# Post-norm tiles on VectorE alone, and squares summed by one-column matmuls

## The chip, the cores and the metric

The kernel runs on one core of one Trainium2 chip. The metric is the device time of one execution in microseconds (us). Before the change the median of three runs is 1139.57 us (1137.53 to 1139.72). PE is TensorE, PEld its weight load, DVE is VectorE, ACT is ScalarE, POOL is GpSimd and SP issues the weight transfers.

## The reference

One inference step of a two-layer encoder on 256 prompt frames and 64 sample frames, 320 rows in all, with a model width of 1024. Layer 0 mixes by attention, layer 1 by an mLSTM. Around each mixer and each channel mixer stand two RMS norms:

```
def rmsnorm(x, g):
    xf = x.astype(jnp.float32)
    y = xf * lax.rsqrt(jnp.mean(xf * xf, axis=-1, keepdims=True) + EPS)
    return (y * g.astype(jnp.float32)).astype(x.dtype)
...
        h = rmsnorm(x, prm['ln_mix_pre'][i])
...
        x = x + rmsnorm(mix, prm['ln_mix_post'][i])
        cst = None if conv_state is None else conv_state[i]
        f, cs = conv_ffn(rmsnorm(x, prm['ln_ffn_pre'][i]), ...)
        x = x + rmsnorm(f, prm['ln_ffn_post'][i])
        x = x + jax.nn.sigmoid(x @ prm['w_ple_gate'][i]) * (pe[i] @ prm['w_ple'][i])
```

So there are eight norms, in this order in each layer: mixpre, mixpost, ffnpre, ffnpost.

## The kernel before

Activations are held transposed: `xT`, `mix`, `sqb`, `hH`, `hL` are eight tiles of 128 features by 320 rows. Every projection is done in units: a weight block of 128x1024 (`raw`) is split by ACT into a high part `wh` (`hi`, L1151) and by DVE into a low part `wl` (`lo`, L1433), and each of its eight 128x128 pieces is used by three matmuls of 320 columns (high by high, low by high, high by low). The inputs are split too: `hH`, `hL` before the mixers and the FFN, `hidden_hi`, `hidden_lo` (`OH`, `OL`) before the gate. A ring of four weight buffers (R = 4) and the banks 0 to 3 are shared by all units. Each engine has one queue, written out by hand; semaphores join them.

A norm needs the row sums of squares. ACT writes the squares of a tile into `sqb`. POOL (DVE in mixpre0) adds tiles 1 to 6 one after the other to tile 0 (`add_squares`, L403). `stats` (L698) then has PE sum tile 0 and tile 7 over the partitions: `sqb` is the weight operand, a single column of ones is the moving one, three matmuls for a tile (one for each block of rows), six in all. DVE scales the sums (`ms`, L1442), POOL raises them to the power -0.5 (`rcol`, L512), DVE makes three diagonal matrices of them (L1447) and PE spreads them over all partitions by three matmuls with a matrix of ones (`spread_rms`, L706), into bank 5.

A **post-norm** (mixpost, ffnpost) multiplies each of the eight tiles of `mix` by that row factor and adds it to `xT`. DVE does tiles 0, 1, 3, 5 and 7 (L1465, L1467, straight from bank 5) and POOL tiles 2, 4 and 6 (L554, L556). POOL does not read banks here: `spread_post` has PE repeat the three spreading matmuls into bank 7, and ACT copies them into `rstd2` (L1163). Between its pairs DVE also writes the low part of the next input tile (`hL`, L1437, or `hidden_lo`, L1910) as soon as ACT has written the high part (L1155 or L1386), and one or three weight splits.

The projection behind a post-norm starts before all tiles are there: `ahead` (L671 on) takes three units at once (two for the recurrent input), tile by tile. For a tile it does two matmuls of each unit with the high part (L680), then one of each with the low part (L683): nine matmuls in ffnpre and in the gate, six in mixpre1. It waits for the high and for the low part of each tile. The **pre-norms** ffnpre and mixpre1 are summed in the meantime, since their row factor is only applied when results are read: POOL adds the squares while `ahead` runs, and `stats` follows `ahead`. mixpre1 comes behind the gate stage of layer 0, in which DVE and ACT finish `xT` tile by tile.

Of the kernel before, what the change touches and what calls it, by code (L numbers as in the profile page):

```python
# [15 lines left out]
ACT = mybir.ActivationFunctionType  # L16
# [5 lines left out]
P = 128  # L22
# [133 lines left out]

POOL_TILES = [2, 4, 6]
VECTOR_TILES = [j for j in range(KT) if j not in POOL_TILES]

# [6 lines left out]
def encoder_step(nc, I, O):  # L166
    ctx = ExitStack()
    with ctx:
        def sb(name, shape, dt=F32):
            return ctx.enter_context(nc.sbuf_tensor(name, shape, dt))  # L170
# [3 lines left out]
        def sem(name):  # L174

            if name not in made:
                made[name] = ctx.enter_context(nc.semaphore(name))

            return made[name]
# [108 lines left out]
        rstd = sb("rstd", [P, T])  # L288
        rstd2 = sb("rstd2", [P, T])
        PC = sb("PC", [P, 2, P])  # L290
# [100 lines left out]
        def x_added(eng, stage, j):  # L391

            name, mine = ("x_pool", POOL_TILES) if j in POOL_TILES else ("x_vector", VECTOR_TILES)
            eng.wait_ge(sem(name), len(mine) * (NORMS[stage] // 2) + mine.index(j) + 1)

        def add_squares(eng, ops, stage):

            for j in range(1, KT - 1):
                k = (KT - 2) * NORMS[stage] + j
                eng.wait_ge(sem("sq"), 8 * NORMS[stage] + j + 1)  # L400
                if j > 1:
                    eng.wait_ge(sem("sq_added"), k - 1)
                ops.tensor_tensor(sqb[:, 0, :], sqb[:, 0, :], sqb[:, j, :], ALU.add).then_inc(sem("sq_added"), 1)  # L403
# [68 lines left out]
        def _(pool):  # L472
# [74 lines left out]

            def post_pool(stage):

                inverse_rms(stage)  # L550
                pool.wait_ge(sem("rms_copied"), NORMS[stage] // 2 + 1)
                for i, j in enumerate(POOL_TILES):
                    k = len(POOL_TILES) * (NORMS[stage] // 2) + i + 1
                    g.tensor_tensor(mix[:, j, :], mix[:, j, :], rstd2[:], ALU.mult).then_inc(sem("post_pool"), 1)  # L554
                    pool.wait_ge(sem("post_pool"), k)
                    g.tensor_tensor(xT[:, j, :], xT[:, j, :], mix[:, j, :], ALU.add).then_inc(sem("x_pool"), 1)  # L556

            for l in range(2):
# [32 lines left out]
                else:  # L591
                    add_squares(pool, g, "mixpre1")
                    inverse_rms("mixpre1")
# [30 lines left out]
                add_squares(pool, g, f"mixpost{l}")  # L624
                post_pool(f"mixpost{l}")
                pool.wait_ge(st, 16 * n_st[0])
                pool.sem_inc(sem("scratch_out"), 1)
                add_squares(pool, g, f"ffnpre{l}")
                inverse_rms(f"ffnpre{l}")

# [12 lines left out]
                add_squares(pool, g, f"ffnpost{l}")  # L643
                post_pool(f"ffnpost{l}")
                pool.wait_ge(st, 16 * n_st[0])
# [3 lines left out]
        def _(pe):  # L649
# [20 lines left out]

            def ahead(us, gs, rh, rl, hi_wait, lo_wait):  # L671

                for k in range(8):
                    hi_wait(k)
                    for u, gi in zip(us, gs):
                        if k == 0:
                            bank_free(pe, gi)
                            pe.wait_ge(lo_ready, u + 1)
                        for w in (wh, wl):
                            mmul(gbank(gi)[:, 0:T], w[:, u % R, k * P:(k + 1) * P], rh[:, k, :], start=w is wh and k == 0, stop=False)  # L680
                    lo_wait(k)
                    for u, gi in zip(us, gs):
                        m = mmul(gbank(gi)[:, 0:T], wh[:, u % R, k * P:(k + 1) * P], rl[:, k, :], start=False, stop=k == 7)  # L683
                        if k == 7:
                            m.then_inc(unit_used, 1)
# [4 lines left out]
            def stats(stage):  # L690

                for j in (0, KT - 1):
                    if j:
                        pe.wait_ge(sem("sq"), 8 * NORMS[stage] + KT)
                    else:
                        pe.wait_ge(sem("sq_added"), (KT - 2) * (NORMS[stage] + 1))
                    for t, c in enumerate((0, P, T - P)):
                        m = mmul(bank[4][:, t:t + 1], sqb[:, j, c:c + P], ones[:, 0:1], start=j == 0 and t == 0, stop=j > 0,  # L698
                                 skip_group_check=True)
                m.then_inc(sem("sq_sum"), 1)  # L700

            def spread_rms(stage, b=5, signal="rms_rows"):
# [4 lines left out]
                m.then_inc(sem(signal), 1)  # L707

            def spread_post(stage):

                spread_rms(stage)
                spread_rms(stage, 7, "rms_again")

# [222 lines left out]
            def input_recurrent():  # L936
                for e in recurrent_events():
                    name, a = e[0], e[1:]
                    if name == "unit":
                        if a[0] == 0:  # L940
                            ahead([UNITS["in1"], UNITS["in1"] + 1], [gid("in1", 0), gid("in1", 1)], hH, hL, *prenorm_waits("mixpre1"))
                        elif a[0] > 1:
                            in_unit(1, a[0], rms_at("mixpre1", 7) if a[0] == 2 else None)
                    elif name == "half":
                        in_unit(1, a[0], ks=range(4 * a[1], 4 * a[1] + 4))
                    elif name == "stats":
                        stats("mixpre1")
                    elif name == "narrow":
# [103 lines left out]
            for l in range(2):  # L1052
# [8 lines left out]
                for i in range(3 if l == 0 else 2, 8):  # L1061
# [3 lines left out]
                stats(f"mixpost{l}")  # L1065
                spread_post(f"mixpost{l}")

                u0, g0 = UNITS[f"up{l}"], gid(f"up{l}", 0)
                ahead(range(u0, u0 + AHEAD), range(g0, g0 + AHEAD), hH, hL,
                      *prenorm_waits(f"ffnpre{l}"))  # L1070
                stats(f"ffnpre{l}")
                bank_free(pe, g0 + 3)
# [21 lines left out]
                for i in range(8):  # L1094
                    if i == 3:
                        spread_post(f"ffnpost{l}")
                    gi = gid(f"ple{l}", i)
                    bank_free(pe, gi)
                    u = UNITS[f"ple{l}"] + i // 4
                    pe.wait_ge(lo_ready, u + 1)  # L1100
                    out = gbank(gi)[:, 0:T]
                    for k in range(2):
                        c = k * 512 + (i % 4) * P
                        a, b = wh[:, u % R, c:c + P], wl[:, u % R, c:c + P]
                        mmul(out, a, peH[:, 2 * l + k, :], start=k == 0, stop=False)
                        mmul(out, a, peL[:, 2 * l + k, :], start=False, stop=False)
                        m = mmul(out, b, peH[:, 2 * l + k, :], start=False, stop=k == 1)
                    m.then_inc(unit_used if i % 4 == 3 else done(gi), 1)
# [25 lines left out]
        def _(act):  # L1134
# [17 lines left out]

            def prenorm(l, j, col, between=None):

                A(hH[:, j, :], xT[:, j, :], ACT.Copy, scale=NC[:, l, col + j:col + j + 1]).then_inc(sem("h_hi"), 1)  # L1155
                if between:
                    between()
                A(sqb[:, j, :], xT[:, j, :], ACT.Square).then_inc(sem("sq"), 1)

            def rms_for_pool(stage):  # L1160

                act.wait_ge(sem("rms_again"), NORMS[stage] // 2 + 1)
                A(rstd2[:], bank[7][:, 0:T], ACT.Copy).then_inc(sem("rms_copied"), 1)  # L1163

# [162 lines left out]
            for l in range(2):  # L1327
# [11 lines left out]
                for j in range(KT):  # L1339
                    x_added(act, f"mixpost{l}", j)  # L1340
                    prenorm(l, j, 80, (lambda: rms_for_pool(f"mixpost{l}")) if j == 0 else None)

# [45 lines left out]
                for i in range(3):  # L1388
                    ple_copy(i)
                rms_for_pool(f"ffnpost{l}")  # L1390
                ple_copy(3)
# [30 lines left out]
        def _(dve):  # L1422
# [32 lines left out]
            def postnorm(stage, low, between):  # L1455

                rms_diagonal(stage)
                if 0 in between:
                    lo(between[0])  # L1460
                dve.wait_ge(sem("rms_rows"), NORMS[stage] + 1)
                k0 = len(VECTOR_TILES) * (NORMS[stage] // 2)
                lows = 0
                for i, j in enumerate(VECTOR_TILES):
                    V.tensor_tensor(mix[:, j, :], mix[:, j, :], bank[5][:, 0:T], ALU.mult).then_inc(sem("post_vector"), 1)  # L1465
                    dve.wait_ge(sem("post_vector"), k0 + i + 1)
                    V.tensor_tensor(xT[:, j, :], xT[:, j, :], mix[:, j, :], ALU.add).then_inc(sem("x_vector"), 1)  # L1467
                    if i + 1 in between:
                        lo(between[i + 1])
                    while i and lows < j:  # L1470
                        low(lows)
                        lows += 1
                low(7)
# [481 lines left out]
```

## Time and profile before

| | |
|---|---|
| median of three runs | 1139.57 us |
| profiled execution, its own time | 1137.24 us |
| its span | 1135.4 us |
| granted TensorE clock, mean | 0.986 |
| PE busy | 1101.6 us (97%) |
| DVE busy | 689.1 us (61%) |
| ACT busy | 540.8 us (48%) |
| POOL busy | 258.1 us (23%) |

The span is the time from the first to the last instruction of the profiled execution. A row of a timeline gives the start and the length of an instruction, or of a merged run of equal ones (x3), and in brackets the idle time before it and what ended it.
### The profile page before, as it was taken

Reading aid. Unit: us, or ns where it says so; the run is one execution under the profiler, and the core shown is the slowest. Engines: PE = TensorE matmul, PEld = TensorE weight load, DVE = VectorE, ACT = ScalarE, POOL = GpSimd, SP = SyncE. Lnnn points to the kernel's source line nnn. Section 1 sums busy time; section 2 is a strip of 40 time slices with the busy share of each in tenths; the row PEclk is TensorE's granted clock in tenths of the full one; section 3 lists DMA queues with packets and bytes.
Section 4 is the critical chain, followed back from the end, with each engine's and each line's share of the span. In section 5 each row is a group of like instructions: output and inputs, shape, how many; then the busy total and the mean of one; then the engine's idle time right before and its main releaser. Section 6 shows DMA issues by size and latency. Waiting matters only on the chain.

```text
span 1135.4 us, 20638 instructions
## 1 busy us (share of the span) xinstructions
PE 1101.6 (97%) x7433; PEld 1056.6 (93%) x7433; DVE 689.1 (61%) x1274; ACT 540.8 (48%) x932; POOL 258.1 (23%) x386
## 2 busy tenths in 40 slices
PE   9699998999999999999999999989999999999998
PEld 8679898999999999999989767989999999999997
DVE  5577637777777753336867466377777777533364
ACT  5155644555555543334635444445555555433343
POOL 5400045222333311002212001352222222110020
PEclk9899998999999999999999999989999999999999
DMA  8523251555555555543554312715555555555541
GB/s 205 162 74 93 76 148 57 164 159 159 150 149 151 153 151 150 150 149 115 139 155 114 93 56 75 149 57 151 166 163 148 148 148 148 149 151 150 152 126 47
DMA packets 281543, 150.40 MB, mean 132 GB/s; under 512 B 5528, under 2 KB 278112, under 8 KB 281488
## 3 DMA queue, kind: packets, MB, share of 16 engines
q1 hardware_dynamic: 278832, 144.20, 44.5%
q0 software_dynamic: 2512, 5.40, 2.1%
q8 instruction: 38, 0.62, 0.2%
q14 instruction: 17, 0.14, 0.0%
q10 hardware_dynamic: 144, 0.05, 0.0%
HBM read 145.54 MB, written 4.08 MB: 132 GB/s over the span
## 4 chain that ended last, share of the span: by engine, by line
PE 90%; DVE 5%; ACT 2%; POOL 1%; issue 1%; DMA 0%; ACTq 0%; DVEq 0%; POOLq 0%
PE bank L656 26%; PE bank L658 25%; PE bank L657 25%; PE bank L680 2%; PE bank L683 1%; PE bank L1020 1%; DVE hL L1437 1%; ACT wh L1151 1%; DVE wl L1433 1%; PE bank L698 1%; PE bank L1034 1%; PE bank L720 1%; DVE xT L1467 1%; DVE hidden_lo L1910 1%; PE bank L706 1%
## 5 line engine op out<-in xcount | busy, mean ns | idle before, releaser
L1433 DVE TENSOR_TENSOR wl<-raw,wh 128x1024 fp32r<-128x1024 f32 x270 | 333.8, 1237 | 253.7 <-ACT wh L1151 251.8
L656 PE MATMUL bank<-hH,wh 128*128 128x320 f32 x1280 | 402.8, 315 | 0.5 <-ACT Vaug L1305 0.5
L657 PE MATMUL bank<-hL,wh 128*128 128x320 f32 x1280 | 397.5, 311 | 0.0
L658 PE MATMUL bank<-hH,wl 128*128 128x320 f32 x1280 | 397.3, 310 | 0.0
L1151 ACT ACTIVATE wh<-raw 128x1024 fp32r<-128x1024 f32 x270 | 284.5, 1055 | 210.8 <-PE bank L658 195.7
L656 PEld LDWEIGHTS bank<-hH,wh 128*128 128x128 f32 x1280 | 241.9, 189 | 5.8 <-issue 3.3
L657 PEld LDWEIGHTS bank<-hL,wh 128*128 128x128 f32 x1280 | 242.0, 189 | 0.1
L658 PEld LDWEIGHTS bank<-hH,wl 128*128 128x128 f32 x1280 | 241.8, 189 | 0.0
L656 PE MATMUL bank<-hidden_hi,wh 128*128 128x320 f32 x720 | 224.5, 312 | 2.5 <-issue 1.2
L658 PE MATMUL bank<-hidden_hi,wl 128*128 128x320 f32 x720 | 223.4, 310 | 0.0
L657 PE MATMUL bank<-hidden_lo,wh 128*128 128x320 f32 x720 | 223.4, 310 | 0.0
L656 PEld LDWEIGHTS bank<-hidden_hi,wh 128*128 128x128 f32 x720 | 135.8, 189 | 3.4 <-issue 1.4
L657 PEld LDWEIGHTS bank<-hidden_lo,wh 128*128 128x128 f32 x720 | 135.8, 189 | 0.0
L658 PEld LDWEIGHTS bank<-hidden_hi,wl 128*128 128x128 f32 x720 | 135.7, 188 | 0.0
L635 POOL TENSOR_TENSOR fb<-cv,us 128x256 f32<-128x256 f32 x64 | 44.3, 692 | 313.9 <-DVE us L1890 198.4
L403 POOL TENSOR_TENSOR sqb<-sqb 128x320 f32<-128x320 f32 x42 | 43.5, 1036 | 203.4 <-ACT sqb L1374 146.0
L1359 ACT ACTIVATE cv<-cv 128x322 f32<-128x322 f32 x64 | 30.4, 474 | 100.8 <-DVE cv L1885 100.8
L1885 DVE SCALAR_TENSOR_TENSOR cv<-gp,PC,cv 128x322 f32<-128x322 f32 x128 | 70.6, 551 | 7.7
L1363 ACT ACTIVATE hidden_hi<-fb 128x320 f32 (+1 forms) x64 | 30.2, 472 | 79.3 <-POOL cs L639 79.3
L639 POOL COPY cs<-gp 128x4 f32 x64 | 62.9, 983 | 0.0
L1894 DVE TENSOR_TENSOR hidden_lo<-fb,hidden_hi 128x320 f32 (+1 forms) x64 | 31.4, 490 | 44.2 <-ACT hidden_hi L1363 44.2
L1356 ACT ACTIVATE cv<-gp,PC 128x322 f32<-128x322 f32 x64 | 42.1, 659 | 22.6 <-DVE gp L1877 21.1
(372 smaller groups left out, 1116.5 us busy)
## 6 DMA issues: line engine op xcount, KB each, us to landing
raw<-in_w_ffn_up SPq DMA_DIRECT2D x128, 512.0 KB, 4.1
raw<-in_w_ffn_down SPq DMA_DIRECT2D x64, 512.0 KB, 3.9
raw<-in_w_rec_in SPq DMA_DIRECT2D x24, 512.0 KB, 3.9
raw<-in_w_att_in SPq DMA_DIRECT2D x18, 512.0 KB, 5.0
raw<-in_w_ple_gate SPq DMA_DIRECT2D x16, 512.0 KB, 4.0
raw<-in_w_att_out SPq DMA_DIRECT2D x8, 512.0 KB, 3.9
raw<-in_w_rec_out SPq DMA_DIRECT2D x8, 512.0 KB, 3.9
raw<-in_w_ple SPq DMA_DIRECT2D x4, 512.0 KB, 3.5
```

Of the source, the lines that this page charges most:

```text
L403: ops.tensor_tensor(sqb[:, 0, :], sqb[:, 0, :], sqb[:, j, :], ALU.add).then_inc(sem("sq_added"), 1)
L635: g.tensor_tensor(fb[:, s, 0:TP], cv[:, s, 0:TP], us[:, s, 0:TP], ALU.mult)
L639: g.tensor_copy(dst, tail).then_inc(sem(f"f{l}"), 1)
L656: mmul(out, a, rh[:, k, :], start=first, stop=False)
L657: mmul(out, a, rl[:, k, :], start=False, stop=False)
L658: m = mmul(out, b, rh[:, k, :], start=False, stop=last)
L1151: A(wh[:, u % R, :], raw[:, u % R, :], ACT.Copy).then_inc(hi_ready, 1)
L1356: A(cv[:, s, :], gp[:, s, 2:T + 4], ACT.Identity, scale=PC[:, l, bass.ds(j + 64, 1)], bias=PC[:, l, bass.ds(j + 96, 1)]).then_inc(sem(f"cv ...
L1359: A(cv[:, s, :], cv[:, s, :], ACT.Gelu_apprx_tanh).then_inc(sem(f"gelu{l}"), 1)
L1433: V.tensor_tensor(wl[:, u % R, :], raw[:, u % R, :], wh[:, u % R, :].bitcast(F32), ALU.subtract).then_inc(lo_ready, 1)
L1885: V.scalar_tensor_tensor(out=cv[:, s, :], in0=gp[:, s, tap:tap + T + 2], scalar=PC[:, l, bass.ds(j + 32 * tap, 1)], in1=cv[:, s, :], op0=A ...
L1894: V.tensor_tensor(FL[:, bass.ds(j, 1), :].rearrange("p a t -> p (a t)"), fb[:, s, :], FH[:, bass.ds(j, 1), :].rearrange("p a t -> p (a t)" ...
```

## The change

GpSimd loses its share of the post-norms: all eight tiles are multiplied and added by VectorE, the second spreading into bank 7 and ScalarE's copy into `rstd2` go. For ffnpre0, mixpre1 and ffnpre1 GpSimd's additions of squares go too: PE sums each of the eight tiles by three one-column matmuls (`tile_sums`), those of tile k - 2 ahead of tile k inside `ahead`, and those of tiles 6 and 7 behind it. mixpre0, mixpost and ffnpost keep the additions and `stats`.

```
-POOL_TILES = [2, 4, 6]
-VECTOR_TILES = [j for j in range(KT) if j not in POOL_TILES]
+ADDED = ["mixpre0", "mixpost0", "ffnpost0", "mixpost1", "ffnpost1"]
...
                 add_squares(pool, g, f"mixpost{l}")
-                post_pool(f"mixpost{l}")
+                inverse_rms(f"mixpost{l}")
                 pool.wait_ge(st, 16 * n_st[0])
                 pool.sem_inc(sem("scratch_out"), 1)
-                add_squares(pool, g, f"ffnpre{l}")
                 inverse_rms(f"ffnpre{l}")
...
-            def ahead(us, gs, rh, rl, hi_wait, lo_wait):
+            def ahead(us, gs, rh, rl, hi_wait, lo_wait, summed=None):
 
                 for k in range(8):
+                    if summed and k > 1:
+                        tile_sums(summed, k - 2)
                     hi_wait(k)
...
+            def tile_sums(stage, j):
+
+                pe.wait_ge(sem("sq"), 8 * NORMS[stage] + j + 1)
+                for t, c in enumerate((0, P, T - P)):
+                    m = mmul(bank[4][:, t:t + 1], sqb[:, j, c:c + P], ones[:, 0:1], start=j == 0 and t == 0, stop=j == KT - 1,
+                             skip_group_check=True)
+                if j == KT - 1:
+                    m.then_inc(sem("sq_sum"), 1)
...
-            def spread_post(stage):
-
-                spread_rms(stage)
-                spread_rms(stage, 7, "rms_again")
...
                 stats(f"mixpost{l}")
-                spread_post(f"mixpost{l}")
+                spread_rms(f"mixpost{l}")
...
                 ahead(range(u0, u0 + AHEAD), range(g0, g0 + AHEAD), hH, hL,
-                      *prenorm_waits(f"ffnpre{l}"))
-                stats(f"ffnpre{l}")
+                      *prenorm_waits(f"ffnpre{l}"), f"ffnpre{l}")
+                tile_sums(f"ffnpre{l}", 6)
+                tile_sums(f"ffnpre{l}", 7)
...
-                for i, j in enumerate(VECTOR_TILES):
+                for j in range(KT):
                     V.tensor_tensor(mix[:, j, :], mix[:, j, :], bank[5][:, 0:T], ALU.mult).then_inc(sem("post_vector"), 1)
-                    dve.wait_ge(sem("post_vector"), k0 + i + 1)
+                    dve.wait_ge(sem("post_vector"), k0 + j + 1)
                     V.tensor_tensor(xT[:, j, :], xT[:, j, :], mix[:, j, :], ALU.add).then_inc(sem("x_vector"), 1)
-                    if i + 1 in between:
-                        lo(between[i + 1])
-                    while i and lows < j:
-                        low(lows)
-                        lows += 1
+                    if j + 1 in between:
+                        lo(between[j + 1])
+                    if j:
+                        low(j - 1)
                 low(7)
```

PE's queue in the `ahead` of ffnpre0, from the low parts of tile 0 on. Before:

```order
830 L683 MATMUL bank<-hL,wh 128x320 x3
831 L680 MATMUL bank<-hH,wh 128x320
832 L680 MATMUL bank<-hH,wl 128x320
833 L680 MATMUL bank<-hH,wh 128x320
834 L680 MATMUL bank<-hH,wl 128x320
835 L680 MATMUL bank<-hH,wh 128x320
836 L680 MATMUL bank<-hH,wl 128x320
837 L683 MATMUL bank<-hL,wh 128x320 x3
```

Now, from the low parts of tile 1 on:

```order
835 L672 MATMUL bank<-hL,wh 128x320 x3
836 L695 MATMUL bank<-ones,sqb 128x1 x3
837 L669 MATMUL bank<-hH,wh 128x320
838 L669 MATMUL bank<-hH,wl 128x320
839 L669 MATMUL bank<-hH,wh 128x320
840 L669 MATMUL bank<-hH,wl 128x320
841 L669 MATMUL bank<-hH,wh 128x320
842 L669 MATMUL bank<-hH,wl 128x320
843 L672 MATMUL bank<-hL,wh 128x320 x3
844 L695 MATMUL bank<-ones,sqb 128x1 x3
```

Three one-column matmuls now stand behind the low parts of each of the tiles 1 to 6, and six behind those of tile 7, where the six of `stats` stood before.

DVE's queue in the post-norm ffnpost0 (`hidden_lo` is the low part of the gate's input, `wl` a weight split). Before:

```order
320 L1433 TENSOR_TENSOR wl<-raw,wh 128x1024
321 L1910 TENSOR_TENSOR hidden_lo<-xT,hidden_hi 128x320
322 L1465 TENSOR_TENSOR mix<-mix,bank 128x320
323 L1467 TENSOR_TENSOR xT<-xT,mix 128x320
324 L1910 TENSOR_TENSOR hidden_lo<-xT,hidden_hi 128x320 x2
325 L1465 TENSOR_TENSOR mix<-mix,bank 128x320
326 L1467 TENSOR_TENSOR xT<-xT,mix 128x320
327 L1433 TENSOR_TENSOR wl<-raw,wh 128x1024
328 L1910 TENSOR_TENSOR hidden_lo<-xT,hidden_hi 128x320 x2
```

Now:

```order
329 L1420 TENSOR_TENSOR wl<-raw,wh 128x1024
330 L1896 TENSOR_TENSOR hidden_lo<-xT,hidden_hi 128x320
331 L1452 TENSOR_TENSOR mix<-mix,bank 128x320
332 L1454 TENSOR_TENSOR xT<-xT,mix 128x320
333 L1896 TENSOR_TENSOR hidden_lo<-xT,hidden_hi 128x320
334 L1452 TENSOR_TENSOR mix<-mix,bank 128x320
335 L1454 TENSOR_TENSOR xT<-xT,mix 128x320
336 L1420 TENSOR_TENSOR wl<-raw,wh 128x1024
337 L1896 TENSOR_TENSOR hidden_lo<-xT,hidden_hi 128x320
```

One pair and one low part now alternate for every tile, and the third weight split stands behind the fourth tile in both.

POOL's queue from the squares of mixpost0 on. Before:

```order
86 L403 TENSOR_TENSOR sqb<-sqb 128x320 x6
87 L512 TENSOR_TENSOR rcol<-ms,cst 128x3
88 L554 TENSOR_TENSOR mix<-mix,rstd 128x320
89 L556 TENSOR_TENSOR xT<-xT,mix 128x320
```

Now:

```order
86 L402 TENSOR_TENSOR sqb<-sqb 128x320 x6
87 L511 TENSOR_TENSOR rcol<-ms,cst 128x3 x2
```

POOL goes from the inverse of mixpost0 straight to that of ffnpre0: its three pairs and six additions are gone.

## Rows read from the trace of the kernel before

**Rows 1.** Page, part 1: busy time; part 4: the chain that ended last

```profile
PE 1101.6 (97%) x7433; PEld 1056.6 (93%) x7433; DVE 689.1 (61%) x1274; ACT 540.8 (48%) x932; POOL 258.1 (23%) x386
...
PE 90%; DVE 5%; ACT 2%; POOL 1%; issue 1%; DMA 0%; ACTq 0%; DVEq 0%; POOLq 0%
```

**Rows 2.** PE's waits by line and releaser: us in total, times, longest

```profile
PE bank L706 <- DVE cv L1447: 3.2, 2, 1.6
PE bank L683 <- DVE hL L1437: 2.3, 5, 0.8
PE bank L683 <- DVE hidden_lo L1910: 1.8, 4, 0.6
PE bank L680 <- ACT hH L1155: 1.4, 2, 1.0
```

**Rows 3.** Timeline of PE, mixpre0: six one-column matmuls inside a unit

```profile
25.12 0.31 PE L658 MATMUL bank<-hH,wl 128*128 128x320 f32 x1
25.27 1.39 PE L698 MATMUL bank<-ones,sqb 128*128 128x1 f32 x12
...
26.90 0.31 PE L658 MATMUL bank<-hH,wl 128*128 128x320 f32 x1
```

**Rows 4.** Timeline of PE, ffnpre0: three spreading matmuls inside a unit

```profile
195.99 0.31 PE L658 MATMUL bank<-hH,wl 128*128 128x320 f32 x1
196.14 0.78 PE L706 MATMUL bank<-cv,ones 128*128 128x128 f32 x6
...
196.96 0.31 PE L657 MATMUL bank<-hL,wh 128*128 128x320 f32 x1
```

**Rows 5.** Timeline of PE, ffnpre0: first matmul of `ahead`, first behind the sums

```profile
178.13 0.64 PE L680 MATMUL bank<-hH,wh 128*128 128x320 f32 x1 [1.03 <-ACT hH L1155]
...
193.86 0.39 PE L656 MATMUL bank<-hH,wh 128*128 128x320 f32 x1
```

**Rows 6.** Timeline of PE, `ahead` of ffnpre1, one wait

```profile
747.33 0.31 PE L680 MATMUL bank<-hH,wl 128*128 128x320 f32 x1
748.45 0.73 PE L683 MATMUL bank<-hL,wh 128*128 128x320 f32 x3 [0.81 <-DVE hL L1437]
```

**Rows 7.** Timeline of PE, ffnpost0, both spreadings

```profile
526.38 1.45 PE L706 MATMUL bank<-cv,ones 128*128 128x128 f32 x12
527.64 0.39 PE L1105 MATMUL bank<-peH,wh 128*128 128x320 f32 x1
```

**Rows 8.** Timeline of DVE, ffnpost0

```profile
527.20 0.49 DVE L1465 TENSOR_TENSOR mix<-mix,bank 128x320 f32<-128x320 f32 x1 [0.32 <-PE bank L706]
...
528.13 0.48 DVE L1465 TENSOR_TENSOR mix<-mix,bank 128x320 f32<-128x320 f32 x1
...
530.23 1.23 DVE L1433 TENSOR_TENSOR wl<-raw,wh 128x1024 fp32r<-128x1024 f32 x1 [0.61 <-ACT wh L1151]
...
533.55 2.25 DVE L1910 TENSOR_TENSOR hidden_lo<-xT,hidden_hi 128x320 fp32r<-128x320 f32 x2
...
539.51 1.29 DVE L1910 TENSOR_TENSOR hidden_lo<-xT,hidden_hi 128x320 fp32r<-128x320 f32 x3
```

**Rows 9.** Timeline of DVE, mixpost0

```profile
178.32 0.55 DVE L1437 SCALAR_TENSOR_TENSOR hL<-xT,NC,hH 128x320 fp32r<-128x320 f32 x1
...
188.21 3.34 DVE L1437 SCALAR_TENSOR_TENSOR hL<-xT,NC,hH 128x320 fp32r<-128x320 f32 x3
```

**Rows 10.** Stretches of one us: length, PE busy, granted clock, DMA share, GB/s

```profile
177.00:178.00 1.00, 0.10 (x1) 0.50 0.00 0
...
184.00:185.00 1.00, 1.00 (x9) 1.00 1.08 325
...
741.00:742.00 1.00, 1.00 (x7) 0.50 0.00 0
...
748.00:749.00 1.00, 0.55 (x3) 1.00 0.19 48
```

**Rows 11.** One stretch, mixpre1: PE, PEld, DVE, ACT, POOL busy; clock

```profile
562.00:575.00 13.00, 13.00 (x94) 12.64 (x93) 9.84 (x17) 5.43 (x9) 6.40 (x9) 1.00 0.58 160
```

More of the change, by code:

```diff
@@ L288, in encoder_step @@
         rstd = sb("rstd", [P, T])
-        rstd2 = sb("rstd2", [P, T])
         PC = sb("PC", [P, 2, P])
@@ L391, in x_added @@
         def x_added(eng, stage, j):
-            name, mine = ("x_pool", POOL_TILES) if j in POOL_TILES else ("x_vector", VECTOR_TILES)
-            eng.wait_ge(sem(name), len(mine) * (NORMS[stage] // 2) + mine.index(j) + 1)
+            eng.wait_ge(sem("x_vector"), KT * (NORMS[stage] // 2) + j + 1)
         def add_squares(eng, ops, stage):
             for j in range(1, KT - 1):
-                k = (KT - 2) * NORMS[stage] + j
+                k = (KT - 2) * ADDED.index(stage) + j
                 eng.wait_ge(sem("sq"), 8 * NORMS[stage] + j + 1)
@@ L546, in store @@
                 n_st[0] += 1
[L548 to L556, printed above, removed]
             for l in range(2):
@@ L591, in _ @@
                 else:
-                    add_squares(pool, g, "mixpre1")
                     inverse_rms("mixpre1")
@@ L643, in _ @@
                 add_squares(pool, g, f"ffnpost{l}")
-                post_pool(f"ffnpost{l}")
+                inverse_rms(f"ffnpost{l}")
                 pool.wait_ge(st, 16 * n_st[0])
@@ L695, in stats @@
                     else:
-                        pe.wait_ge(sem("sq_added"), (KT - 2) * (NORMS[stage] + 1))
+                        pe.wait_ge(sem("sq_added"), (KT - 2) * (ADDED.index(stage) + 1))
                     for t, c in enumerate((0, P, T - P)):
@@ L940, in input_recurrent @@
                         if a[0] == 0:
-                            ahead([UNITS["in1"], UNITS["in1"] + 1], [gid("in1", 0), gid("in1", 1)], hH, hL, *prenorm_waits("mixpre1"))
+                            ahead([UNITS["in1"], UNITS["in1"] + 1], [gid("in1", 0), gid("in1", 1)], hH, hL, *prenorm_waits("mixpre1"), "mixpre1")
                         elif a[0] > 1:
@@ L946, in input_recurrent @@
                     elif name == "stats":
-                        stats("mixpre1")
+                        tile_sums("mixpre1", 6)
+                        tile_sums("mixpre1", 7)
                     elif name == "narrow":
@@ L1095, in _ @@
                     if i == 3:
-                        spread_post(f"ffnpost{l}")
+                        spread_rms(f"ffnpost{l}")
                     gi = gid(f"ple{l}", i)
@@ L1151, in hi, with prenorm @@
                 A(wh[:, u % R, :], raw[:, u % R, :], ACT.Copy).then_inc(hi_ready, 1)
-            def prenorm(l, j, col, between=None):
+            def prenorm(l, j, col):
                 A(hH[:, j, :], xT[:, j, :], ACT.Copy, scale=NC[:, l, col + j:col + j + 1]).then_inc(sem("h_hi"), 1)
-                if between:
-                    between()
                 A(sqb[:, j, :], xT[:, j, :], ACT.Square).then_inc(sem("sq"), 1)
-            def rms_for_pool(stage):
-                act.wait_ge(sem("rms_again"), NORMS[stage] // 2 + 1)
-                A(rstd2[:], bank[7][:, 0:T], ACT.Copy).then_inc(sem("rms_copied"), 1)
             def tok_copy(name, i):
@@ L1340, in _ @@
                     x_added(act, f"mixpost{l}", j)
-                    prenorm(l, j, 80, (lambda: rms_for_pool(f"mixpost{l}")) if j == 0 else None)
+                    prenorm(l, j, 80)
                 act.wait_ge(sem("scratch_out"), l + 1)
@@ L1389, in _ @@
                     ple_copy(i)
-                rms_for_pool(f"ffnpost{l}")
                 ple_copy(3)
@@ L1461, in postnorm @@
                 dve.wait_ge(sem("rms_rows"), NORMS[stage] + 1)
-                k0 = len(VECTOR_TILES) * (NORMS[stage] // 2)
+                k0 = KT * (NORMS[stage] // 2)
                 lows = 0
-                for i, j in enumerate(VECTOR_TILES):
+                for j in range(KT):
                     V.tensor_tensor(mix[:, j, :], mix[:, j, :], bank[5][:, 0:T], ALU.mult).then_inc(sem("post_vector"), 1)
-                    dve.wait_ge(sem("post_vector"), k0 + i + 1)
+                    dve.wait_ge(sem("post_vector"), k0 + j + 1)
                     V.tensor_tensor(xT[:, j, :], xT[:, j, :], mix[:, j, :], ALU.add).then_inc(sem("x_vector"), 1)
-                    if i + 1 in between:
-                        lo(between[i + 1])
-                    while i and lows < j:
-                        low(lows)
-                        lows += 1
+                    if j + 1 in between:
+                        lo(between[j + 1])
+                    if j:
+                        low(j - 1)
                 low(7)
```

## The prediction

> **What bounds the kernel now.** I read the page first: PE is busy for 1101.6 of 1135.4 us, and the chain that ended last lies on PE for 90% and on DVE for 5% [rows 1]. So whatever is put into PE's queue in a full stretch costs its whole length, and work on DVE, ACT or POOL only counts where PE waits for it. Next, PE's waits: around the norms they are few. It waits 3.2 us for DVE's diagonals (the two mixpost stages), 2.3 us in five waits for `hL` (the two ffnpre `ahead`s), 1.8 us in four waits for `hidden_lo` (the two gate `ahead`s) and 1.4 us for the first `hH` [rows 2]. Then the timelines of PE at those places, to turn waits into time: a wait's row counts from the modelled end of the matmul before, but matmuls overlap. In ffnpre1 one matmul starts at 747.33, the next would at 747.48, and starts at 748.45, a loss of 0.97 where the wait says 0.81 [rows 6]. I add 0.16 to each wait: 2.3 + 5 x 0.16 = 3.1 us for `hL`, and 1.8 + 4 x 0.16 = 2.4 us for `hidden_lo`. Last, DVE's timeline of the post-norms, for what its instructions take while POOL works and while it does not.
>
> **Added: one-column matmuls.** The old six of `stats` equal the new last six, so each of the three stages ffnpre0, mixpre1 and ffnpre1 gets 18 more, in six groups of three. What a group costs is seen where such work stands inside a unit. In mixpre0 the matmul before six of them starts at 25.12 and the third of the matmuls after them at 26.90; three steps of 0.15 would be 0.45, so twelve passes cost 1.33 us, six passes 0.67 [rows 3]. The spreading matmuls of ffnpre0 say the same: 195.99 to 196.96 less two steps of 0.15 is 0.67 for six passes [rows 4]. A pass takes about 0.11 us although only one column is streamed. A group is 0.67 us, a stage 6 x 0.67 = 4.0 us, three stages 12.0 us.
>
> Is any of it hidden? In mixpre1 nothing: PE is busy for 13.00 of 13.00 us from 562 to 575 [rows 11], so the whole 4.0 us is on the path. In the two ffnpre stages PE waits 3.1 us in all for `hL`, and this is the cover. DVE's first low part starts at 178.32 and its last end at 191.55, because low parts beside POOL's work take 1.1 us (3.34 for three, 0.55 for a single one without it) [rows 9]. In that stretch DVE will have six pairs of 0.93 us (527.20 to 528.13), a split of 1.2 [rows 8] and eight low parts of 0.5, together 10.8 us: the last ends at about 189.1, with three more tiles done. PE will need nine steps of 0.15 and 0.67 of sums for a tile, 2.0 us, against DVE's 1.4, so it no longer waits for a low part. The 3.1 us go and the sums take their room: ffnpre costs 8.0 - 3.1 = +4.9 us for both layers.
>
> The squares themselves are there in time: ACT writes those of a tile right behind its high part, and PE sums them two tiles later. What follows the sums (mean, power, diagonals, spreading) keeps its distance from the last of them, and PE keeps the same unit to hide it.
>
> **Removed: the second spreading.** In ffnpost it stands in a full stretch of PE: both take 527.64 - 526.38 = 1.26 us, one is 0.63 [rows 7]; 2 x 0.63 = 1.3 us are gained. In mixpost it gains nothing: PE then waits for the first `hH` (1.4 us in two waits, [rows 2]), which comes from DVE's first pair, and that starts behind the first spreading as before. ACT's copy into `rstd2` goes from an engine that PE waits for only at that first `hH`, which stands ahead of the copy.
>
> **Moved: three tiles from POOL to DVE.** In ffnpost I lay out DVE's queue as it now stands: from 527.20 two pairs, 1.9, then it waits for ACT's weight split until 529.6 (530.23 before, [rows 8], earlier by the 0.63 that PE gained), the split to 530.8, then six times low part and pair with the last split among them. Pair 0.93, low part 0.40 (1.29 for three, where POOL is idle, against 2.25 for two where it works [rows 8]), split 1.2. That is 530.8 + 6 x 1.33 + 1.2 + 2 x 0.4 = 540.8. The last low part ends at 539.51 + 1.29 = 540.8 before: DVE carries three more tiles in the same time, and delivers the middle tiles more evenly. PE, starting 0.63 earlier at 1.3 us for a tile, now runs level with DVE's 1.33. Of the 2.4 us of waits I leave 0.3 and count 2.1 us gained in both layers.
>
> POOL's 18 additions in the three pre-norms go too. In mixpre1 they lengthen DVE's instructions, but DVE is busy for 9.84 of 13 us there and PE never waits [rows 11]: nothing.
>
> **Sum.** +12.0 - 3.1 - 1.3 - 2.1 = +5.5 us. The profiled execution took 1137.24 us, which gives 1142.7; the median of the runs is 1139.57, which gives 1145.1. The four times known lie in two pairs, near 1137.4 and 1139.6. I take the middle: 1144.
>
> **TensorE's clock.** The granted clock is 0.50, that is 1.2 GHz, from 177 in mixpost0 and 1.00 again by 184, and 0.50 at 741 and 1.00 at 748 in layer 1 [rows 10]; each time PE had stood idle for the diagonals before the fall, and had run dense matmuls for some microseconds before the rise. Nearly 6 us of ffnpre0's `ahead` (178.13 to about 184, [rows 5, 10]) run at half speed, which costs 2.9 us; ffnpre1's part costs that at most. The change leaves the idle time as it is and puts the first sums behind tile 1, so I expect the same stretches, give or take 1.5 us.
>
> **Rivals.**
> Cheap sums: a one-column matmul might cost little between wide ones, its weight load running under a neighbour's columns. With g for a group the sum is 18 g - 6.5, so it decides at g = 0.36 us, and within 0.2% lies 0.23 to 0.49. If a pass took a quarter of what [rows 3] show, g is 0.17 and the time 3.4 us below, 1135. Against it: both rows give 0.67, and one weight load per pass is there in the new place too. Only the first load of each group can hide under a wide matmul, worth 0.1. The Trainium skill ("TensorE: Matmul & The Clock Gate", Back-to-back issue gap) puts the floor between starts at about 25 ns however few the columns. By that figure alone a group of six passes would be 0.15 us and the kernel would gain 3.8 us. The same page (LDWEIGHTS) gives a full weight load 107 ns, and by this the trace agrees, with 0.11 us a pass.
>
> The clock stays low: the sums stream hardly any columns, a third of the time in these `ahead`s, and the rise might come later or a fall come in the middle. One more stretch as long as that of mixpost0 in each of the three stages costs 3 x 3 = 9 us more: 1153. If ffnpre0 stayed low from 184 to its end at 193.86 + 4.0 - 1.5, it would cost 12 us alone. Against it: clock 1.00 through all of mixpre1 [rows 11], which holds the six one-column matmuls of `stats` already. The skill (same page, Part 4) says that PE's transposes do not count as busy for the gate; whether one-column sums are like them no row here tells.
>
> DVE becomes the bound in ffnpost: if low parts stay at 1.1 us (2.25 / 2) instead of 0.40, because POOL is not what slows them, DVE ends 8 x 0.7 = 5.6 us later and PE with it, less its 1.3 us of slack: 2 x 4.3 = 8.6 us more, 1153. Against it: the fast and the slow rows alternate with POOL's work.
>
> No change: one low-clock stretch falls away (2.9 us) and the gate's waits vanish wholly (0.3): 5.5 - 3.2 = +2.3, 1140.8.
>
> **Chances.** The forecast 0.74, with its own range of 1141.3 to 1147.5. The clock 0.07, DVE 0.05, no change 0.08, cheap sums 0.06. 0.2% is 2.3 us, about what a measurement here can tell from nothing. Slower: nearly all of the first and the two dear ones, 0.83. Same: the no-change case and a rest of the forecast, 0.11. Faster 0.06. From 1140.5 to 1149 lies about 0.8: it leaves out the cheap sums, most of the two dear ones and a little of the no-change case.
>
> **What would show it.** Right: in ffnpre0, from the first matmul of `ahead` to the first behind the sums, 15.73 us before [rows 5], now about 18.2; no wait for `hL` left there; six groups of 0.67 us (start to start) in each of the three; low parts on DVE at 0.4 to 0.55 us throughout; PE's waits for `hidden_lo` under 0.5 us in all; one spreading of 0.63 less in ffnpost. Wrong: groups under 0.4 us, a granted clock of 0.50 in mixpre1 or late in ffnpre, or DVE still late with `hidden_lo`.

## The result

The changed kernel takes 1142.62 us (median of 20 runs, 1141.04 to 1155.76), the kernel before 1138.23 us (20 runs, 1137.12 to 1140.38): ratio 1.0039, 95% interval 1.0024 to 1.0053. It is slower by 4.4 us. Forecast were 5.5 us more and 1144.

The profiled execution took 1141.2 us with a span of 1139.5, 4.1 more than before. The page of the changed kernel, busy time and chain:

```profile
PE 1107.7 (97%) x7517; PEld 1064.8 (93%) x7517; DVE 678.9 (60%) x1298; ACT 539.9 (47%) x928; POOL 212.2 (19%) x344
...
PE 93%; ACT 2%; DVE 2%; issue 1%; POOL 1%; DMA 0%; ACTq 0%; POOLq 0%; DVEq 0%
```

POOL lost 46 us of work, and DVE, which took three more tiles in each post-norm, is busy for 10 us less than in [rows 1]. PE has 6 us more, and it is PE that counts: its share of the chain rose from 90% to 93%.

PE's waits of the changed kernel, those that answer to [rows 2]:

```profile
PE bank L669 <- ACT hH L1150: 3.4, 2, 1.7
PE bank L704 <- DVE cv L1434: 3.2, 2, 1.6
```

The waits for `hL` and for `hidden_lo` are gone from the list. The wait for the first `hH` grew from 1.4 to 3.4: the second spreading had only stood where PE waits anyway.

To see where the 4.1 us arose I lay the two timelines of PE side by side, by the start of the same instruction:

| PE instruction | before | after | later by |
|---|---|---|---|
| first spreading, mixpost0 | 175.55 | 176.33 | 0.78 |
| first matmul of `ahead`, ffnpre0 | 178.13 | 178.91 | 0.78 |
| first behind its sums | 193.86 | 196.12 | 2.26 |
| `stats` of ffnpost0 | 522.29 | 524.55 | 2.26 |
| last low part of the gate's `ahead` | 543.69 | 544.04 | 0.35 |
| first matmul of `ahead`, mixpre1 | 561.73 | 562.08 | 0.35 |
| first behind its sums | 570.23 | 574.38 | 4.15 |
| `stats` of mixpost1 | 737.33 | 741.46 | 4.13 |
| first matmul of `ahead`, ffnpre1 | 743.69 | 747.48 | 3.79 |
| first behind its sums | 759.41 | 765.34 | 5.93 |
| `stats` of ffnpost1 | 1087.83 | 1093.76 | 5.93 |
| last low part of the gate's `ahead` | 1109.24 | 1113.27 | 4.03 |

So +1.48 in ffnpre0, +3.80 in mixpre1, +2.14 in ffnpre1, -1.91 in each ffnpost, -0.34 in mixpost1, and +0.78 that arose ahead of mixpost0, where no instruction was changed. All other stages come out equal to 0.02 us. The 0.78 goes with the clock: in the attention stage, from 66 to 72 us, the mean granted clock is 0.50 now (24 matmuls done) and was 0.72 before (28).

A group of sums in ffnpre0 of the changed kernel (PE's timeline):

```profile
184.93 0.72 PE L695 MATMUL bank<-ones,sqb 128*128 128x1 f32 x6
185.51 0.39 PE L669 MATMUL bank<-hH,wh 128*128 128x320 f32 x1
185.75 0.31 PE L669 MATMUL bank<-hH,wl 128*128 128x320 f32 x1
```

Counted from start to start, from 184.93 to 185.75 is 0.82, less one step of 0.15: 0.67 us, as [rows 3] and [rows 4] had it. DVE in ffnpost0 of the changed kernel, to be held against [rows 8]:

```profile
529.46 0.49 DVE L1452 TENSOR_TENSOR mix<-mix,bank 128x320 f32<-128x320 f32 x1 [0.32 <-PE bank L704]
...
534.31 0.48 DVE L1896 TENSOR_TENSOR hidden_lo<-xT,hidden_hi 128x320 fp32r<-128x320 f32 x1
...
542.08 1.11 DVE L1896 TENSOR_TENSOR hidden_lo<-xT,hidden_hi 128x320 fp32r<-128x320 f32 x2
```

Every `hidden_lo` takes 0.48 or 0.49 us; the 1.11 for the last two holds a pause for ACT. From its first pair to its last low part DVE takes 13.7 us where it took 13.6 [rows 8], with three more tiles.

The clock in ffnpre0 and in mixpre1 of the changed kernel (stretches: length, PE, PEld, DVE, ACT and POOL busy, granted clock, DMA share, GB/s):

```profile
180.00:182.00 2.00, 2.00 (x10) 2.00 (x9) 1.97 (x4) 1.07 (x3) 0.00 (x0) 0.56 0.01 4
182.00:184.00 2.00, 2.00 (x17) 2.00 (x16) 1.93 (x6) 0.87 (x2) 0.00 (x0) 1.00 0.27 68
...
562.00:575.00 13.00, 13.00 (x102) 13.00 (x101) 3.70 (x7) 4.77 (x8) 0.14 (x1) 1.00 0.38 103
```

In this execution the clock rose already by 182, where it had risen by 184 before [rows 10]. Read in stretches of one us, PE works in ffnpre0 at half speed from 178.91 to 181.8, and before from 178.13 to 183.8: 2.8 us less, worth 1.4. In ffnpre1 it is 747.48 to 751.8 against 743.69 to 747.0: 1.0 us more, which costs 0.5.

### The profile page after: what moved, and what is told of

Read it like the earlier page. It is cut to its first block, busy times and chain, and to the rows that moved or that the text cites. A ratio compares the mean times of both kernels' runs of the same rounds, so it can differ in the third digit from the quotient of the medians.

```text
span 1139.5 us, 20769 instructions
## 1 busy us (share of the span) xinstructions
PE 1107.7 (97%) x7517; PEld 1064.8 (93%) x7517; DVE 678.9 (60%) x1298; ACT 539.9 (47%) x928; POOL 212.2 (19%) x344
## 4 chain that ended last, share of the span: by engine, by line
PE 93%; ACT 2%; DVE 2%; issue 1%; POOL 1%; DMA 0%; ACTq 0%; POOLq 0%; DVEq 0%
PE bank L643 26%; PE bank L644 25%; PE bank L645 25%; PE bank L669 4%; PE bank L672 2%; PE bank L695 1%; PE bank L1014 1%; PE bank L1028 1%; ACT wh L1146 1%; PE bank L713 1%; PE bank L728 1%; PE bank L874 1%; PE bank L913 0%; DMA sinkb<-in_swa_sink 0%; PE bank L704 0%
## 5 line engine op out<-in xcount | busy, mean ns | idle before, releaser
L402 POOL TENSOR_TENSOR sqb<-sqb 128x320 f32<-128x320 f32 x24 | 24.1, 1004 | 179.2 <-ACT sqb L1362 146.0
```

## The experiments

Ratios are to the kernel before in the same batch of runs: median 1138.13 for e1 to e4, 1138.21 for e5 to e8, 1137.99 for e9 and e10.

A median mixes executions with different stretches at half speed. So this table gives, for the profiled execution of the changed kernel and of four experiments, what each stage takes more or less than before, read from PE's timelines as above (us; a ffnpre or mixpre1 runs from the first matmul of `ahead` to the first behind the sums, a ffnpost from `stats` to the last low part of the gate's `ahead`):

| stage | changed | e1 | e2 | e4 | e9 |
|---|---|---|---|---|---|
| up to ffnpre0 | +0.78 | +0.63 | +0.74 | -0.52 | -0.13 |
| ffnpre0 | +1.48 | +0.66 | +3.23 | -1.41 | +2.75 |
| ffnpost0 | -1.91 | -1.92 | 0.00 | -1.91 | -1.24 |
| mixpre1 | +3.80 | -0.01 | +3.80 | -0.19 | +3.80 |
| recurrent stage | -0.02 | +4.98 | +0.01 | +3.06 | +4.64 |
| mixpost1 | -0.34 | -0.01 | +0.01 | 0.00 | -0.04 |
| ffnpre1 | +2.14 | +0.69 | +2.76 | -2.26 | +1.84 |
| ffnpost1 | -1.90 | -1.91 | -0.01 | -1.91 | -1.24 |

**e1, the moved tiles alone.** The changed kernel with GpSimd's additions and `stats` back in all pre-norms:

```
-ADDED = ["mixpre0", "mixpost0", "ffnpost0", "mixpost1", "ffnpost1"]
+ADDED = [f"{stage}{l}" for l in range(2) for stage in ("mixpre", "mixpost", "ffnpre", "ffnpost")]
...
+                add_squares(pool, g, f"ffnpre{l}")
                 inverse_rms(f"ffnpre{l}")
...
-                tile_sums(f"ffnpre{l}", 6)
-                tile_sums(f"ffnpre{l}", 7)
+                stats(f"ffnpre{l}")
```

> The first half of the change alone: VectorE scales and adds all eight tiles, the second spreading and the row-factor copy are gone, but GpSimd still adds the squares of ffnpre0, mixpre1 and ffnpre1. My theory (the two halves are worth what the places on TensorE say, with opposite signs): each ffnpost about 1.9 us shorter, each ffnpre 0.5 to 1.3 us shorter since some waits for the low parts go, mixpre1 unchanged; together 5 to 6 us faster than before, near 1133, ratio 0.995. Rival (GpSimd's additions, now beside eight pairs of VectorE, slow it at the shared place): VectorE's low parts stay at 1.1 us in ffnpre, TensorE waits more than before there, and only the 3.8 us of ffnpost remain or less.

Measured: 1137.32 us (12 runs, 1133.12 to 1140.29), ratio 0.9984 (0.9970 to 0.9998). The sign is right, the size is not: only the quickest run, 1133.12, shows the 5 us. The mean clock of the runs tells them apart, 0.988 in that one, 0.981 or 0.982 in those near 1140. At a mean clock of 0.986 three of e1's four runs took 1133.95 to 1134.88 (the fourth 1137.20) and the kernel before 1137.10 to 1138.28: 3 to 4 us. The profiled execution is the longest (1140.29); of it and of the kernel before, the same stretch of the recurrent stage:

```profile
592.00:606.00 14.00, 13.25 (x61) 12.47 (x62) 8.73 (x22) 1.06 (x1) 0.00 (x0) 0.63 0.29 75
```

```profile
592.00:606.00 14.00, 13.21 (x94) 12.51 (x93) 11.98 (x32) 2.34 (x3) 0.00 (x0) 1.00 0.30 79
```

There PE runs at 1.2 GHz for some 10 of the 14 us and gets 61 matmuls done where it did 94, in a stage that the edit doesn't touch; the table has it as +4.98. The row ahead of the fall is a wait of 0.79 and short matmuls, but the kernel before has the same wait at the same place and keeps its clock, so the wait alone is not the cause:

```profile
592.75 2.60 PE L967 MATMUL bank<-aT,ident 12*128 12x128 f32 x16 [0.79 <-DVE aT L1790]
```

```profile
593.37 2.04 PE L972 MATMUL bank<-aT,ident 12*128 12x128 f32 x16 [0.79 <-DVE aT L1804]
```

Without that stretch the places touched by the edit give -1.9 in each ffnpost and +0.7 in each ffnpre, 2.5 us gained in this execution and not 5 to 6. So the rival is nearer: PE's waits for `hL` are as long as before, 2.3 us in five (its row below), since POOL's additions still stand beside the low parts, and only the gain of ffnpost, less 1.4, remains.

```profile
PE bank L674 <- DVE hL L1424: 2.3, 5, 0.8
```

**e2, the sums alone.** The kernel before with `tile_sums` in place of the additions and `stats` of ffnpre0, mixpre1 and ffnpre1, GpSimd keeping its three tiles:

```
-                add_squares(pool, g, f"ffnpre{l}")
...
-                stats(f"ffnpre{l}")
+                tile_sums(f"ffnpre{l}", 6)
+                tile_sums(f"ffnpre{l}", 7)
```

> The second half alone: one-column matmuls sum the squares of ffnpre0, mixpre1 and ffnpre1, while GpSimd keeps its three tiles of each post-norm. Theory: 18 groups of 0.67 us are 12.0 us, less 2 to 3 us of waits for low parts that they fill: 9 to 10 us slower than before, near 1148, ratio 1.0085. Rival (cheap sums, the cost of the change coming from the moved tiles): under 3 us slower.

Measured: 1148.74 us (6 runs), ratio 1.0084 (1.0067 to 1.0100), 10.6 us more. The theory holds and cheap sums are out. With e1's -0.8 in the medians the halves add up to 9.8, where the whole change costs 4.4. The table says where the 5.4 us go: the two ffnpre cost 1.35 us in e1 and 5.99 in e2, but only 3.62 in the changed kernel, so there the halves help each other by 3.7 us (0.9 of it by the clock, as worked out in the section on the result; with both halves POOL has no work left beside DVE's low parts). Much of the rest is e1's stretch at half speed, which neither e2's nor the changed kernel's profiled execution has.

**e3, the sums twice.** Each sum of tiles 0 to 5 a second time, into bank 7:

```
+                if j < KT - 2:
+                    for t, c in enumerate((0, P, T - P)):
+                        mmul(bank[7][:, t:t + 1], sqb[:, j, c:c + P], ones[:, 0:1], start=True, stop=True)
```

> The changed kernel with the sums of tiles 0 to 5 made twice, the second time into a spare bank that nothing reads. Theory: TensorE waits for nothing in these stretches any more, so 54 more one-column matmuls (108 passes) cost 0.104 us a pass at the full clock, 11 to 12 us more than the changed kernel: near 1154. Rival (the low clock lasts longer when fewer columns are streamed): over 20 us more, with a granted clock of 0.50 late in ffnpre or in mixpre1. Rival (weight loads hide): under 5 us more.

Measured: 1188.35 us (5 runs, 1185.87 to 1197.6), ratio 1.0431, 46 us more than the changed kernel. My figure was missed by a factor of four, and the rival of the low clock holds: the mean clock lies between 0.949 and 0.958 in all five runs. The longest stretches, in and behind ffnpre0, mixpre1 and ffnpre1:

```profile
188.00:216.00 28.00, 28.00 (x118) 28.00 (x118) 2.98 (x7) 4.41 (x6) 0.85 (x1) 0.50 0.00 1
...
588.00:608.00 20.00, 20.00 (x87) 20.00 (x88) 0.26 (x2) 2.00 (x2) 0.99 (x2) 0.50 0.02 6
...
794.00:824.00 30.00, 30.00 (x128) 30.00 (x128) 3.81 (x9) 4.83 (x8) 0.85 (x1) 0.51 0.01 2
```

PE is busy all the time and stands at 1.2 GHz for 28, 20 and 30 us, half of which is lost in each. It was busy without a gap ahead of the first two falls as well, for 8.00 of 8.00 us from 180 and 26.00 of 26.00 from 560.

**e4, the sums of two tiles only.** The changed kernel with `if summed and k > 7` in place of `k > 1`, and the bank's accumulation started at tile 6: tiles 0 to 5 are left out of these three row factors.

> The changed kernel without the sums of tiles 0 to 5 in ffnpre0, mixpre1 and ffnpre1 (only tiles 6 and 7 are summed there, so these row factors leave out six of eight tiles). Theory: mixpre1 gives back its 4.0 us, each ffnpre somewhat less than 4.0 since TensorE then comes up against VectorE's low parts (1.39 us a tile against 1.32): 10 to 12 us faster than the changed kernel, so 5.5 to 7 us faster than before, near 1132. Rival (cheap sums): within 3 us of the changed kernel.

Measured: 1132.14 us (5 runs), ratio 0.9943 (0.9929 to 0.9956): 10.5 us less than the changed kernel, 6.0 less than before. The theory holds, but the 10.5 us are less than the price of the 18 groups. Between the changed kernel and e4 the table has 2.89 us in ffnpre0, 3.99 in mixpre1 and 4.40 in ffnpre1, 11.3 in all, and e4's profiled execution has 3.06 us in a stretch at half speed of the recurrent stage (a mean of 0.57 from 592 to 600) that the changed kernel's has not. Nor do the sums hide behind anything: e4 has neither sums nor POOL's additions there, and no wait for `hL` is left in its list. DVE's quicker queue alone is enough to take the waits away, and the sums pay their full length.

**e5, the same amount of extra work in wide matmuls.** In place of the second sums of e3:

```
+                if j < KT - 2:
+                    for t in range(4):
+                        mmul(bank[7][:, 0:T], hH[:, j, 0:P], hH[:, j, :], start=True, stop=True)
```

> The run with doubled sums cost 46 us and not 11 to 12, with a granted clock of 0.50 in and behind ffnpre0, mixpre1 and ffnpre1. Here the changed kernel gets about the same amount of extra work at the same places, but in wide matmuls: four of 320 columns (4 x 0.147 = 0.59 us) in place of three more one-column ones (0.62 us), into a spare bank that nothing reads. Theory A (the clock falls because few columns are streamed, not because these stretches are longer): 18 x 0.59 = 10.6 us more than the changed kernel, near 1153, and the clock stays at 1.00 in mixpre1 and late in ffnpre. Theory B (the clock falls from longer stretches of unbroken work there, or from their place): again over 30 us more.

Measured: 1153.44 us (4 runs), ratio 1.0126, 10.8 us more than the changed kernel. Theory A holds to 0.2 us. The two stretches of this kernel:

```profile
188.00:200.00 12.00, 12.00 (x91) 12.00 (x90) 2.36 (x5) 3.33 (x6) 0.00 (x0) 1.00 0.00 0
562.00:588.00 26.00, 26.00 (x193) 25.89 (x192) 11.78 (x20) 8.28 (x15) 3.98 (x7) 1.00 0.40 111
```

Same places, about the same added work at full speed, and a clock of 1.00 where e3 has 0.50. What brought it down in e3 is what the matmuls were, not how long PE was kept busy.

**e6, GpSimd busy beside VectorE.** The changed kernel with twelve additions on a spare tile in each ffnpost:

```
+                pool.wait_ge(sem("rms_rows"), NORMS[f"ffnpost{l}"] + 1)
+                for i in range(12):
+                    g.tensor_tensor(spare[:], spare[:], spare[:], ALU.add).then_inc(sem("spared"), 1)
```

> The changed kernel with twelve GpSimd additions on a tile that nothing else uses, beside VectorE's post-norm of ffnpost in both layers. Theory (GpSimd's work on tiles in SBUF is what slows VectorE's two-input instructions there): hidden_lo at about 1.1 us in place of 0.49, additions to xT at 0.5 to 0.9, VectorE's part 4 to 7 us longer, TensorE waiting for hidden_lo again, and 4 to 6 us more in each layer: 8 to 12 us more than the changed kernel, near 1152. Rival (the slow instructions came from something else, such as ScalarE's reads of the same tiles): the same time as the changed kernel.

Measured: 1149.37 us (5 runs), ratio 1.0096, 6.8 us more than the changed kernel, under the 8 to 12 expected. DVE and PE's waits in it:

```profile
533.91 1.00 DVE L1902 TENSOR_TENSOR hidden_lo<-xT,hidden_hi 128x320 fp32r<-128x320 f32 x1
...
537.62 1.73 DVE L1426 TENSOR_TENSOR wl<-raw,wh 128x1024 fp32r<-128x1024 f32 x1
...
542.99 0.48 DVE L1902 TENSOR_TENSOR hidden_lo<-xT,hidden_hi 128x320 fp32r<-128x320 f32 x1
```

```profile
PE bank L678 <- DVE hidden_lo L1902: 4.1, 3, 1.9
```

`hidden_lo` takes 1.00 us until POOL's twelve are done and 0.48 behind them. Nothing but POOL's work on an unrelated tile was added, so this is what slows DVE. The weight split beside it takes 1.73 us (1.22 alone). The instruction that reads the bank (`mix`, 0.47 us) does not suffer, and neither do the additions to `xT` behind it: 0.49 or 0.50 us, one 0.59. The Trainium skill ("SBUF — State Buffer", Who interferes with whom) says that a VectorE instruction with two SBUF inputs contends with a GpSimd instruction that reads SBUF. The low parts, the split and `mix` agree with it; the additions to `xT`, which have two SBUF inputs as well, show no loss here, and why is open. I had laid POOL's work over all eight low parts; it covered four. By PE's timelines ffnpost0 takes 2.7 us more than in the changed kernel and ffnpost1 3.8, the latter with a clock of 0.57 from 1116 to 1120.

**e7, filler in mixpost.** In the changed kernel, ahead of and behind the spreading of mixpost:

```
+                    mmul(bank[7][:, 0:T], OH[:, 0, 0:P], OH[:, 1, :], start=True, stop=True)
...
                 stats(f"mixpost{l}")
+                filler(9)
                 spread_rms(f"mixpost{l}")
+                filler(9)
```

> The changed kernel with nine matmuls of 320 columns on unused data in front of the spreading in each mixpost and nine behind it, where TensorE waits 1.6 us for the diagonals and 1.7 us for the first high part; nothing reads their result. Theory (the idle time in mixpost is what brings the clock down, and the half-speed start of ffnpre costs 1.4 to 2.9 us a layer): granted clock 1.00 through mixpost and ffnpre, 3 to 5 us faster than the changed kernel, near 1138.5. Rival (the clock's fall has another cause, or the additions delay the spreading): no gain, or up to 2 us slower.

Measured: 1140.01 us (11 runs), ratio 1.0019 (1.0010 to 1.0027), 2.6 us less than the changed kernel: theory, at the low end. The clock over ffnpre0 and ffnpre1 of this kernel:

```profile
178.00:196.00 18.00, 16.82 (x124) 16.44 (x124) 11.12 (x24) 10.52 (x20) 0.10 (x1) 1.00 0.11 30
...
750.00:765.00 15.00, 15.00 (x114) 15.00 (x115) 7.41 (x18) 8.11 (x14) 0.85 (x1) 1.00 0.12 36
```

At half speed PE worked for 2.9 and 4.3 us in the changed kernel, which costs 3.6 us in all. By the timelines the two ffnpre are only 1.0 us shorter than there, and mixpost1 0.3: PE at full speed catches up with DVE and waits 1.7 us for `hL` in the two layers, which is most of what is missing. The remainder of the 2.6 us lies outside these places.

**e8, e1 with the filler.**

> The first half of the change alone (as in e1) with the same matmuls in mixpost. Theory: the 3 to 5 us of the filler add to the 4 to 5 us that the moved tiles give in an execution without further low-clock stretches: 1129 to 1131, ratio 0.993. Rival: TensorE, at full speed from the start of ffnpre, comes up against VectorE's low parts, which GpSimd's additions slow there, and waits away half of the gain: 1132 to 1133.

Measured: 1134.93 us (12 runs, 1132.82 to 1138.99), ratio 0.9975 (0.9962 to 0.9988). Slower than both had it, and nearer to the rival: PE waits 4.3 us for the low part of tile 1 in the two layers, because DVE's weight split stands ahead of it and POOL's additions lengthen both.

```profile
PE bank L674 <- DVE hL L1431: 4.3, 2, 2.1
```

**e9, the second spreading back in ffnpost.** Three more matmuls into bank 7 behind `spread_rms(f"ffnpost{l}")` in the changed kernel.

> The changed kernel with the second spreading of ffnpost put back on TensorE (into bank 7, read by nothing). Theory: it stands in a full stretch and costs its 0.63 us, and TensorE then starts the gate's ahead 0.63 later, where it runs level with VectorE, so little is hidden: 0.8 to 1.3 us more than the changed kernel for both layers, near 1143.6. Rival (it is hidden behind VectorE's low parts): the same time as the changed kernel.

Measured: 1143.41 us (6 runs, 1142.75 to 1147.66), 0.8 us more than the changed kernel. The medians alone don't refute the rival, since the runs of one kernel differ by more. The timelines do: each ffnpost gains 1.24 us on the kernel before where the changed kernel gains 1.91 and 1.90 (table), so the second spreading costs 0.67 us in each layer, 1.3 in both, and nothing of it is hidden.

**e10, the weight split moved.** In e8:

```
-                postnorm(..., {3: UNITS[f"out{l}"] + 7 + R})
+                postnorm(..., {})
+                lo(UNITS[f"out{l}"] + 7 + R)
```

> The first half of the change with the filler in mixpost (e8), and in mixpost VectorE's weight split of unit 3 behind the eighth low part instead of behind the third tile. Theory: the split of 1.2 to 1.9 us stands between tile 2 and the low part of tile 1, which TensorE waits for at full clock (4.3 us in two waits in e8); with it out of the way about 1 us a layer comes back: 1132 to 1133.5, ratio 0.9955. Rival: GpSimd's additions keep VectorE behind TensorE all the same, and the time is that of e8, 1134 to 1135.

Measured: 1131.87 us (6 runs, 1131.73 to 1135.61), ratio 0.9949 (0.9933 to 0.9965). It beats both kernels: 6.1 us under the one before, 10.7 under the changed one. PE's waits for `hL` fell from 4.3 to 2.4 us, and four of six runs lie within 0.2 us. By the timelines each ffnpre is 1.5 us shorter than in e8, together the 3.1 of the medians. But e8's clock stood at 0.50 from 183 to 186 and from 746 to 749, behind its long waits, and e10's at 1.00, so how much is the wait and how much the clock is not told apart. Nor was the kernel before run with the filler: what e10 gains by the moved tiles alone is not measured.

```profile
PE bank L674 <- DVE hL L1431: 2.4, 6, 0.4
```

## Why the prediction was right

**The added sums.** Forecast 0.67 us a group and 12.0 in all; the group measures 0.67. mixpre1 shows +3.80 for 4.0, and e4, held against the changed kernel, 3.99 there and 11.3 in the three stages, before the clock's part in the ffnpre. The step held.

**The cover in ffnpre.** Forecast +4.9 us for both layers, measured +1.48 and +2.14, 3.6 in all. My sign of being right, 18.2 us for ffnpre0, was missed: it took 17.2. The waits for `hL` did go, as forecast, and e4 shows that they go without the sums. They go because PE also starts these stages at half speed: in e7, at full speed, 1.7 us of them come back. Of the missing 1.3 us 0.9 is a term that I set to nothing: PE worked at half speed for 2.8 us less in ffnpre0 and 1.0 us more in ffnpre1. e9, with the same instructions up to the end of ffnpre0, took 1.27 us longer there (table), so this part varies between executions. The other 0.4 us stay unexplained.

**The second spreading.** Nothing in mixpost, as forecast (the wait for `hH` took its place); mixpost1's -0.34 us arise ahead of the spreading, and their cause is not shown. In ffnpost it is one of two parts of the 1.91 us gained per layer, where 0.63 + 1.05 = 1.7 was forecast. e9's timelines give 0.67 of it per layer, so the waits gave back 1.24, where 1.05 was forecast.

**Three tiles from POOL to DVE.** The layout of DVE's queue came out to 0.1 us (13.7 us from first pair to last low part, 13.6 laid out), and PE's waits for `hidden_lo` fell off the list. That this rests on POOL being idle, e6 shows; while it is, the rival of DVE as the bound is refuted.

**The clock.** I gave it 0.07. It is not the rule, and something like it shows in a few executions: one of 20 runs of the changed kernel took 1155.76 us with a mean clock of 0.975, one of six of e2 took 1164.87 with 0.971, against 0.984 to 0.988 in the others, and no run of the kernel before went over 1141.4. e3 and e5 show that one-column sums can do this. That it was a stage with sums in those two runs is only argued, for neither was profiled; the size, 13 and 16 us, is that of the 12 us worked out for one ffnpre stage. The row that I held against it (clock 1.00 in mixpre1 with six such matmuls) was too weak an argument, since the change puts 24 there.

**The sum.** 5.5 forecast, 4.4 measured in the medians and 4.0 by the table. The changed kernel is slower because 18 groups of sums cost 12 us and waits, spreading and slow low parts give back only 8.2 (6.5 forecast): 8.0 - 3.6 = 4.4 in the two ffnpre and 3.8 in the two ffnpost. That the sum came out so near is in part luck: the 1.7 us given back beyond the forecast, half of them the clock's, are partly offset by the 0.78 us that a stretch at half speed added ahead of the change. The moved tiles alone are a gain, 0.8 us in the medians and 3 to 4 at an equal clock (e1), the sums alone a loss (e2).

## What to carry to other kernels

A sum over partitions by one-column matmuls costs 0.11 us a pass here, though one column is streamed, and on a TensorE that is busy throughout the price was paid whole: 3.8 us in mixpre1 for six groups of 0.67. Take such a sum over from an idle engine only if more than this is gained elsewhere. When GpSimd shares tiles with VectorE, price what its presence does to VectorE's instructions (the low parts took 1.00 us in place of 0.48) before counting its help: VectorE did eight tiles alone as quickly as five beside it. And read the clock before and after: it was worth 2.6 us in the medians to fill the idle gaps of 1.6 and 1.7 us in front of a full stretch with useless wide matmuls, in each of two layers.

## What the runs showed of the hardware

The granted clock fell to 0.50 while PE was busy without a gap, when half of its time or more went to one-column matmuls (e3, at full speed 1.33 us of them to 1.32 us of wide ones for a tile in ffnpre), and stayed at 1.00 in the same stretches with about the same time added in 320-column ones (e5): 46 against 11 us. That the few columns are what matters, and not something else in these matmuls, is likely and not shown. The Trainium skill ("TensorE: Matmul & The Clock Gate", HAM oscillation) speaks of idle gaps as what throttles; e7 agrees with it, e3 shows a fall without any gap.

Executions of one kernel differ in which stretches run at half speed: e1 between 1133.1 and 1140.3 us with mean clocks of 0.988 and 0.982. A change that gains 3 to 4 us at an equal clock can show 0.8 in the median for that. Why the stretch at 592 to 606 us came in e1 and not in the profiled execution of the kernel before stays open. e4 (0.57 from 592 to 600), e9 (0.51 from 600 to 610) and e6 (0.51 from 604 to 611) have one in the same stage, e5 (0.61 from 608 to 612) too, and the changed kernel, e2, e7, e8 and e10 have none, so it goes neither with the sums nor with the moved tiles.
